# The causal masks of two attention stages: a 32-bit table in place of two bf16 squares

## The chip, the cores and the metric

The program runs on one core of a Trainium2 chip. A core has five engines that run side by side and wait for each other through semaphores: TensorE (PE, matrix products; its loads of the stationary operand are listed apart as PEld), VectorE (DVE), ScalarE (ACT), GpSimd (POOL) and SyncE (SP), which here only issues transfers. The metric is the device time of one execution in microseconds (us).

## The reference

Two decoder layers over 256 tokens of width 1024, all in 32-bit floats. Each layer is a half feed-forward block, a mixer and another half feed-forward block, with a layer norm behind each. The mixer of the first layer is a sparse attention of 16 heads with three branches (compressed, selected, window), that of the second a differential attention of 8 heads with two score maps each. What the change touches is the causal mask, which the reference writes as a choice:

```
    s = jnp.where(okw[None, :, None, None, :], s, NEG)       # first layer, NEG = -1e30
    mask = (kpos[None, :] <= t[:, None])[None, None]         # second layer
    return jax.nn.softmax(jnp.where(mask, s, NEG), axis=-1)
```

At 256 tokens the window and the number of selected blocks cover the whole past, so the selected and the window branch too are plain causal attention.

## The kernel before

Weights are streamed in units of 1 MB through four slots. Every product of a weight matrix is made of three products of "single-pass 32-bit" operands (the kernel's type F32R): high part by high part, high by low and low by high. Five kinds of stage follow each other: feed-forward (four times), the projections into the first attention, its output projection, the projections of shared keys and values, and the query and output projection of the second attention.

The attention runs by jobs. A token tile is 128 queries. A job of tile 0 has two heads and so four score maps of 128 keys; a job of tile 1 has one head and two maps of 256 keys. The first attention (`NSA_JOBS`) has 8 jobs of tile 0 and 16 of tile 1, the second (`DIFF_JOBS`) 4 and 8. The order of the work is written out by hand: in `job_steps` step i issues the scores of job i, the transposes of the probabilities of job i-2 and the product with the values of job i-3. Between the job's parts stand transposes of queries and keys and, in the second attention, pieces of projections.

The mask is added by TensorE: a product of an identity square (stationary operand) with a table that is 0 on and below the diagonal and -1e30 above it (moving operand) is accumulated into the score bank in PSUM. In a job of tile 0 it comes first, over four copies of the table (`masks(4)`, 512 columns; L1872 in `both_maps`, L1720 in `scores`). In a job of tile 1 it comes last, over the second half of both maps (`masks(2)`, 256 columns; L1881, L1727), and its end tells VectorE that the scores are complete (`score_full`); VectorE then takes the row maxima (L1168), ScalarE the exponentials (L797, L810 and L817).

Both squares are cut out of one table of the host, `squares`, which lands in a scratch area during the first feed-forward stage. VectorE copies from it four times, between two splits of weights (L1196 to L1199): the 32-bit identity `id_r`, half of it once more behind it, then the identity and the mask table in bf16, `id_bf` and `diag_bf`. The copies raise `masks_ready`, for which TensorE waits ahead of the fourth unit of the first stage (L1596), and `acc_free`. The same `diag_bf` serves at the start as a square of ones: TensorE multiplies it with itself 40 times (`warm_up`, L1755) while the first weights are under way. The 32-bit `id_r` is also the identity of every transpose in the kernel (L1537), through a view as plain 32-bit float.

Of the kernel before, what the change touches and what calls it, by code (L numbers as in the profile page):

```python
# [19 lines left out]
F32R = mybir.dt.float32r  # L20
BF16 = mybir.dt.bfloat16
# [5 lines left out]
P = 128  # L27
# [204 lines left out]
def build_program(nc, x_in, x_turned, const, squares_in, w_gate_up, w_downs, ln_g, ln_b, w_in, w_out_a,  # L232
                  cmp_pos, cmp_w1, cmp_b1, cmp_w2, w_kv, w_q, lambdas, subln_g, w_out_b, out):
    with ExitStack() as ctx:
        def sb(name, shape, dt=F32, scope=ctx):
            return scope.enter_context(nc.sbuf_tensor(name, shape, dt))

        def sem(name):
            return ctx.enter_context(nc.semaphore(name))
# [12 lines left out]
        w1k = norm_gb[:].rearrange("p a (b h) -> p (a b) h", h=HID)  # L252
        cst = sb("cst", [P, C_COLS])
        id_r = sb("id_r", [P, P + DH], F32R)
        id_bf = sb("id_bf", [P, P], BF16)
        diag_bf = sb("diag_bf", [P, P], BF16)
        pos_sb = sb("pos_sb", [P, 2, CMP_BLOCK // 2])
        b1_sb = sb("b1_sb", [P, 2])
        w2_sb = sb("w2_sb", [P, 2, DH])
# [48 lines left out]
        squares = y[:, 1, 0:2 * P]  # L308
# [25 lines left out]
        aux = ctx.enter_context(nc.psum_tensor("aux", [P, 2, 512], F32))  # L334
# [17 lines left out]
        warm_ready = sem("warm_ready")  # L352
# [11 lines left out]
        acc_free = sem("acc_free")  # L364
# [18 lines left out]
        masks_ready = sem("masks_ready")  # L383
# [27 lines left out]

        ident = id_r[:, 0:P].bitcast(F32)
        swap = id_r[:, DH:DH + P]
        cos2 = cst[:, C_COS:C_COS + 32].rearrange("p (t r) -> p t r", t=TOKS)
        sin2 = cst[:, C_SIN:C_SIN + 32].rearrange("p (t r) -> p t r", t=TOKS)
        cmp_mask = cst[:, C_CMP:C_CMP + 32].rearrange("p (t c) -> p t c", t=TOKS)
# [9 lines left out]
        def bc(ap, *shape):  # L426
            return ap.broadcast_to(list(shape))
# [254 lines left out]
        def _(act):  # L682
# [103 lines left out]
            def exps(kind, jobs, i, base):  # L786

                _, tok, heads, _ = jobs[i]
                width = P * (tok + 1)
                bank = diff_bank[i] if kind == "diff" else score_bank[i % 3]  # L790
                act.wait_ge(max_ready, base + i + 1)
                if i >= 3:
                    act.wait_ge(tr_full, TURN_OF["p", kind, i - 3] + 1)
                k = 0
                for h in heads:
                    for m in range(2):
                        ins = act.activation(probs[:, i % 3, k * width:(k + 1) * width],  # L797
                                             bank[:, k * width:(k + 1) * width], ACT.Exp,
                                             bias=neg_max[:, i % 3, k:k + 1],
                                             accum_out=sums[:, tok, m, h:h + 1])  # L800
                        k += 1
                ins.then_inc(exp_done, 1)
# [168 lines left out]
        def _(dve):  # L971
# [200 lines left out]
            def split_piece(j, k):  # L1172

                part = slice(k * 512, (k + 1) * 512)
                dve.wait_ge(piece_hi, 4 * j + k + 1)
                dve.tensor_tensor(w_lo[:, j, part], raw[:, j, part], w_hi[:, j, part].bitcast(F32),
                                  ALU.subtract).then_inc(piece_lo, 1)

            def turned_low(part):

                kts = slice(2 * part, 2 * part + 2)
                dve.wait_ge(turned_hi, part + 1)
                dve.tensor_tensor(xt_lo[:, kts], x_raw[:, kts], xt_hi[:, kts].bitcast(F32), ALU.subtract)

            dve.memset(diag_bf[:], 1.0).then_inc(warm_ready, 1)
            for j in range(4):
                for k in range(4):
                    if j < 2 and k % 2 == 0:
                        turned_low(2 * j + k // 2)
                    split_piece(j, k)  # L1190
                dve.wait_ge(piece_lo, 4 * (j + 1))
                dve.sem_inc(lo_ready, 1)
                if j == 2:
                    dve.wait_ge(squares_landed, 16)
                    dve.wait_ge(unit_used, 1)
                    dve.tensor_copy(id_r[:, 0:P], squares[:, 0:P])  # L1196
                    dve.tensor_copy(id_r[:, P:P + DH], squares[:, 0:DH]).then_inc(masks_ready, 1)
                    dve.tensor_copy(id_bf[:], squares[:, 0:P]).then_inc(acc_free, 1)
                    dve.tensor_copy(diag_bf[:], squares[:, P:2 * P]).then_inc(masks_ready, 1)  # L1199
            ffn_stage("ffn0", lambda: None)  # L1200


# [13 lines left out]
            for b in range(2):  # L1216
# [5 lines left out]
                for g in range(NSA_GROUPS):  # L1222
                    for r in range(2):
                        rr = slice(r * DH, (r + 1) * DH)
                        lanes = trb[rr, t % 2, g * SEQ:(g + 1) * SEQ].rearrange("p (c l r) -> p c l r", l=8, r=2)
                        for a in range(2):
                            ins = dve.tensor_tensor(
                                blk[rr, b, 8 * a:8 * a + 8, g * N_CMP:(g + 1) * N_CMP],
                                lanes[:, a:a + N_CMP, :, r].rearrange("p c l -> p l c"),
                                bc(pos_sb[rr, b, 8 * a:8 * a + 8].unsqueeze(2), DH, 8, N_CMP), ALU.add)  # L1230
# [15 lines left out]
            for g in range(NSA_GROUPS):  # L1246
                ins = dve.tensor_copy(hid_rep[:, g, :, 0:N_CMP],
                                      bc(hid[:, 1:2, g * N_CMP:(g + 1) * N_CMP], P, 8, N_CMP))
            ins.then_inc(cmp_ready, 1)
            dve.wait_ge(cmp_full, 1)  # L1250
            for r in range(2):
                rr = slice(r * DH, (r + 1) * DH)
                ins = dve.tensor_copy(kcb[rr, :, r, 0:N_CMP],
                                      aux[rr, 0, 64:64 + 2 * N_CMP].rearrange("p (g c) -> p g c", g=2))
# [3 lines left out]
            for g in range(NSA_GROUPS):  # L1258
                ins = dve.tensor_tensor(vcb[:, g], bc(aux[:, 1, 64 + g * DH:64 + (g + 1) * DH].unsqueeze(1), P, 8, DH),
                                        bc(heads8, P, 8, DH), ALU.mult)  # L1260
# [223 lines left out]
        def _(pe):  # L1484
# [223 lines left out]

            def masks(maps):

                return diag_bf[:].unsqueeze(1).broadcast_to([P, maps, P])

            def scores(jobs, i, bank, q_t, key_t):


                _, tok, heads, _ = jobs[i]
                width = P * (tok + 1)
                maps = [(h, m) for h in heads for m in range(2)]
                if tok == 0:
                    pe.matmul(bank.rearrange("p (m c) -> p m c", c=P), id_bf[:], masks(4), start=True, stop=False)  # L1720
                for k, (h, m) in enumerate(maps):
                    for part in range(2):
                        ins = pe.matmul(bank[:, k * width:(k + 1) * width], q_t(h, m)[:, tok * P:(tok + 1) * P],
                                        key_t(h, m, part)[:, 0:width], start=(tok == 1 and k == 0 and part == 0),
                                        stop=(tok == 0 and part == 1 and k == len(maps) - 1))
                if tok == 1:
                    ins = pe.matmul(bank.rearrange("p (m c) -> p m c", m=2)[:, :, P:2 * P], id_bf[:], masks(2),  # L1727
                                    start=False, stop=True)
                ins.then_inc(score_full, 1)

# [21 lines left out]
            def warm_up(n):  # L1752

                for _ in range(n):
                    pe.matmul(aux[:, 0, 0:P], diag_bf[:], diag_bf[:], start=True, stop=True)  # L1755


            pe.wait_ge(warm_ready, 1)
            warm_up(40)
            ffn_stage("ffn0", lambda: None, ("x", "start"), True)  # L1760

# [105 lines left out]
            def both_maps(i):  # L1867

                _, tok, heads, _ = NSA_JOBS[i]
                bank = score_bank[i % 3]  # L1870
                if tok == 0:
                    pe.matmul(bank.rearrange("p (m c) -> p m c", c=P), id_bf[:], masks(4), start=True, stop=False)  # L1872
                for k, h in enumerate(heads):
                    both = bank[:, 2 * k * P:2 * (k + 1) * P] if tok == 0 else bank
                    both = both.rearrange("p (m c) -> p m c", m=2)
                    for part in range(2):
                        ins = pe.matmul(both, nqs[:, h, tok * P:(tok + 1) * P],
                                        nks[:, part, :, h // 8, 0:P * (tok + 1)], start=(tok == 1 and part == 0),
                                        stop=(tok == 0 and part == 1 and h == heads[-1]))
                if tok == 1:  # L1880
                    ins = pe.matmul(both[:, :, P:2 * P], id_bf[:], masks(2), start=False, stop=True)  # L1881
                ins.then_inc(score_full, 1)

            for i, sc, tr, pv in job_steps(NSA_JOBS):
# [114 lines left out]
            for i, sc, tr, pv in job_steps(DIFF_JOBS):  # L1999
# [8 lines left out]
                if sc:  # L2008
                    if i >= 8:
                        pe.wait_ge(exp_done, len(NSA_JOBS) + i - 1)  # L2010
                    elif i >= 4:
                        pe.wait_ge(exp_done, len(NSA_JOBS) + i - 3)
                    scores(DIFF_JOBS, i, diff_bank[i], lambda h, m: dqs[:, map_slot(h, m)],
                           lambda h, m, part: dks[:, part, map_slot(h, m)])
# [107 lines left out]
```

## Time and profile before

| | |
|---|---|
| median of 3 runs | 1018.58 us (1017.99 to 1020.78) |
| the profiled execution, whole | 1017.42 us |
| its span, first to last instruction | 1015.6 us |
| TensorE busy | 998.8 us |
| VectorE, ScalarE, GpSimd busy | 664.5, 469.6, 113.9 us |
| DMA traffic | 181.58 MB, mean 179 GB/s |
| mean granted TensorE clock | 0.998 of full speed |

The profiled execution takes 1.8 us more than its span, which lie before the first and after the last instruction. TensorE's busy time overlaps with itself: matmuls are pipelined, and the recorded duration of one holds its way through the array. What one costs in a row of matmuls is read from the chain that ended last, where each piece is the time by which it moved the end.

### The profile page before, as it was taken

The numbers are of one execution on the slowest core, as the hardware profiler recorded it, in microseconds if no ns is written. First come the engines' busy times: TensorE is split into PE (matmuls) and PEld (weight loads), VectorE is DVE, ScalarE is ACT, GpSimd is POOL, SyncE is SP. The second block draws the span as 40 slices with busy tenths as digits, with TensorE's granted clock in tenths as the row PEclk, the third lists the DMA queues.
The fourth block names the chain that finished last, engine by engine and source line by source line (L and its number), as shares of the span: only waits on it lengthen the run. The fifth ranks groups of instructions, "written<-read, shape, count | busy, mean of one in ns | idle before, by whom it ended". The sixth has DMA issues, their size and how long they took to land.

```text
span 1015.6 us, 13541 instructions
## 1 busy us (share of the span) xinstructions
PE 998.8 (98%) x5374; PEld 849.8 (84%) x5374; DVE 664.5 (65%) x645; ACT 469.6 (46%) x632; POOL 113.9 (11%) x149
## 2 busy tenths in 40 slices
PE   9999999999999999999999999999997999999997
PEld 7888888888888888888888888888886888888885
DVE  5876763765856667773575567773688877677544
ACT  7544433445864443342444343342467655434430
POOL 0020000223920100000022000000036110000000
PEclk9999999999999999999999999999999999999999
DMA  9866554650333755544457655644466366556431
GB/s 336 290 212 221 199 210 169 199 215 1 90 96 103 250 169 192 212 174 166 166 168 255 220 186 185 219 175 165 166 194 138 124 208 207 166 173 215 152 122 42
DMA packets 80060, 181.58 MB, mean 179 GB/s; under 512 B 3392, under 2 KB 9680, under 8 KB 80016
## 3 DMA queue, kind: packets, MB, share of 16 engines
q1 hardware_dynamic: 73312, 170.21, 48.1%
q0 software_dynamic: 6704, 10.76, 3.9%
q8 instruction: 31, 0.51, 0.2%
q14 instruction: 13, 0.11, 0.0%
HBM read 177.81 MB, written 1.05 MB: 176 GB/s over the span
## 4 chain that ended last, share of the span: by engine, by line
PE 94%; DVE 3%; ACT 2%; DMA 1%; issue 0%; POOL 0%; SPq 0%; POOLq 0%; DVEq 0%; ACTq 0%
PE acc L1487 15%; PE acc L1489 15%; PE acc L1488 14%; PE acc L1587 13%; PE aux L1587 7%; PE acc L1589 7%; PE trb L1587 6%; PE aux L1589 4%; PE trb L1537 4%; PE trb L1589 3%; PE acc L1745 1%; PE acc L1605 1%; PE acc L1608 1%; PE acc L1609 1%; PE aux L1789 1%; DMA raw<-ffn_gate_up 1%
## 5 line engine op out<-in xcount | busy, mean ns | idle before, releaser
L983 DVE TENSOR_TENSOR w_lo<-raw,w_hi 128x2048 fp32r<-128x2048 f32 x148 | 336.5, 2283 | 173.1 <-ACT w_hi L689 173.0
L689 ACT ACTIVATE w_hi<-raw 128x2048 fp32r<-128x2048 f32 x148 | 280.4, 1903 | 151.4 <-PE acc L1489 124.3
L1587 PE MATMUL acc<-xt,w_hi 128*128 128x512 f32 x576 | 205.0, 395 | 0.0
L1589 PE MATMUL acc<-xt,w_lo 128*128 128x256 f32 x576 | 161.6, 280 | 0.0
L1487 PE MATMUL acc<-w_hi,ht_hi 128*128 128x512 f32 x352 | 137.0, 389 | 0.0
L1489 PE MATMUL acc<-w_hi,ht_lo 128*128 128x512 f32 x352 | 136.8, 389 | 0.0
L1488 PE MATMUL acc<-w_lo,ht_hi 128*128 128x512 f32 x352 | 136.8, 389 | 0.0
L1587 PEld LDWEIGHTS acc<-xt,w_hi 128*128 128x128 f32 x576 | 108.0, 187 | 25.4
L1487 PE MATMUL acc<-w_hi,xt 128*128 128x512 f32 (+1 forms) x320 | 127.3, 398 | 0.2 <-DVE xt L998 0.2
L1489 PE MATMUL acc<-w_hi,xt 128*128 128x512 f32 (+1 forms) x320 | 123.5, 386 | 0.0
L1488 PE MATMUL acc<-w_lo,xt 128*128 128x512 f32 (+1 forms) x320 | 123.4, 386 | 0.0
L1587 PE MATMUL aux<-xt,w_hi 128*128 128x512 f32 x320 | 114.3, 396 | 0.0
L1589 PEld LDWEIGHTS acc<-xt,w_lo 128*128 128x128 f32 x576 | 108.8, 189 | 0.0
L559 POOL TENSOR_SCALAR rstd<-total 128x1 f32<-128x1 f32 x11 | 11.7, 1065 | 729.2 <-ACT aux L730 729.2
L1587 PE MATMUL trb<-xt,w_hi 128*128 128x512 f32 x256 | 91.0, 395 | 0.0
L1589 PE MATMUL aux<-xt,w_lo 128*128 128x256 f32 x320 | 89.7, 280 | 0.0
L1489 PEld LDWEIGHTS acc<-w_hi,ht_lo 128*128 128x128 f32 x352 | 66.1, 188 | 13.7
L1487 PEld LDWEIGHTS acc<-w_hi,ht_hi 128*128 128x128 f32 x352 | 66.1, 188 | 13.7
L1488 PEld LDWEIGHTS acc<-w_lo,ht_hi 128*128 128x128 f32 x352 | 66.1, 188 | 13.5
L748 ACT ACTIVATE ht_hi<-y 128x512 f32 (+1 forms) x36 | 22.1, 631 | 117.9 <-DVE y L1072 117.5
L1587 PEld LDWEIGHTS aux<-xt,w_hi 128*128 128x128 f32 x320 | 60.0, 188 | 14.3 <-DVE y L1051 0.4
L1589 PE MATMUL trb<-xt,w_lo 128*128 128x256 f32 x256 | 71.8, 280 | 0.0
(234 smaller groups left out, 1315.7 us busy)
## 6 DMA issues: line engine op xcount, KB each, us to landing
raw<-ffn_gate_up SPq DMA_DIRECT2D x84, 1024.0 KB, 5.2
raw<-ffn_w_down SPq DMA_DIRECT2D x44, 1024.0 KB, 4.8
raw<-w_kv SPq DMA_DIRECT2D x8, 1024.0 KB, 6.2
raw<-w_in SPq DMA_DIRECT2D x6, 1024.0 KB, 5.2
raw<-ffn_gate_up SPq DMA_DIRECT2D x16, 256.0 KB, 6.5
raw<-w_out_a SPq DMA_DIRECT2D x4, 1024.0 KB, 6.0
raw<-w_q SPq DMA_DIRECT2D x4, 1024.0 KB, 5.0
raw<-w_out_b SPq DMA_DIRECT2D x4, 1024.0 KB, 5.4
```

What stands on the lines that cost most here:

```text
L559: link(pool.tensor_scalar(rstd[:, tok, 0:1], total[:, tok, 3:4], 1.0 / D, EPS, ALU.mult, ALU.add))
L689: act.activation(w_hi[:, slot, 0:k * c], raw[:, slot, 0:k * c], ACT.Copy).then_inc(hi_ready, 1)
L748: act.activation(ht_hi[:, bass.ds(kt + 2 * part, 2), :], h_nat[:, part].rearrange("p (k s) -> p k s", s=SEQ), ACT.Copy).then_inc(wide_hi, 1)
L983: dve.tensor_tensor(w_lo[:, slot, 0:k * c], raw[:, slot, 0:k * c], w_hi[:, slot, 0:k * c].bitcast(F32), ALU.subtract).then_inc(lo_ready, 1)
L1487: pe.matmul(out_ap, s_hi, hi, start=first, stop=False)
L1488: pe.matmul(out_ap, s_hi, lo, start=False, stop=False)
L1489: return pe.matmul(out_ap, s_lo, hi, start=False, stop=last)
L1537: ins = pe.transpose(trb[:, bank, j * P:(j + 1) * P], b, ident)
L1587: pe.matmul(bank.rearrange("p (a s) -> p a s", a=2), hi[:, k, cols], xt[:, :, kt, :], start=(kt == 0), stop=False)
L1589: ins = pe.matmul(bank[:, 0:SEQ], lo[:, k, cols], xt_hi[:, kt, :], start=False, stop=(kt == KT - 1))
L1605: pe.matmul(bank[tok], x_h[tok], hi[:, k, :], start=(kt == 0), stop=False)
L1608: pe.matmul(bank[tok], x_h[tok], lo[:, k, :], start=False, stop=False)
```

## The change

The two bf16 squares go. A new table `diag_r` holds the mask in the single-pass 32-bit format, and the four mask products take the 32-bit identity `id_r`, which was there already, as their stationary operand. One of four copies on VectorE goes, and `acc_free` is raised by an instruction of its own behind the copy of `diag_r`. The square of ones for the warm-up moves into the first columns of `cst`, an area that the constants fill later, and stays bf16. No instruction of any engine changes its place: TensorE has as many rows as before, in the same order.

```
-        id_bf = sb("id_bf", [P, P], BF16)
-        diag_bf = sb("diag_bf", [P, P], BF16)
+        diag_r = sb("diag_r", [P, P], F32R)
...
+        warm = cst[:, 0:P // 2].bitcast(BF16)
...
-            dve.memset(diag_bf[:], 1.0).then_inc(warm_ready, 1)
+            dve.memset(warm, 1.0).then_inc(warm_ready, 1)
...
                     dve.tensor_copy(id_r[:, 0:P], squares[:, 0:P])
                     dve.tensor_copy(id_r[:, P:P + DH], squares[:, 0:DH]).then_inc(masks_ready, 1)
-                    dve.tensor_copy(id_bf[:], squares[:, 0:P]).then_inc(acc_free, 1)
-                    dve.tensor_copy(diag_bf[:], squares[:, P:2 * P]).then_inc(masks_ready, 1)
+                    dve.tensor_copy(diag_r[:], squares[:, P:2 * P]).then_inc(masks_ready, 1)
+                    dve.sem_inc(acc_free, 1)
...
             def masks(maps):
 
-                return diag_bf[:].unsqueeze(1).broadcast_to([P, maps, P])
+                return diag_r[:].unsqueeze(1).broadcast_to([P, maps, P])
...
                 if tok == 0:
-                    pe.matmul(bank.rearrange("p (m c) -> p m c", c=P), id_bf[:], masks(4), start=True, stop=False)
+                    pe.matmul(bank.rearrange("p (m c) -> p m c", c=P), id_r[:, 0:P], masks(4), start=True, stop=False)
...
                 if tok == 1:
-                    ins = pe.matmul(bank.rearrange("p (m c) -> p m c", m=2)[:, :, P:2 * P], id_bf[:], masks(2),
+                    ins = pe.matmul(bank.rearrange("p (m c) -> p m c", m=2)[:, :, P:2 * P], id_r[:, 0:P], masks(2),
                                     start=False, stop=True)
...
-                    pe.matmul(aux[:, 0, 0:P], diag_bf[:], diag_bf[:], start=True, stop=True)
+                    pe.matmul(aux[:, 0, 0:P], warm, warm, start=True, stop=True)
```

The lines L1872 and L1881 of the first attention are changed in the same way as L1720 and L1727, which are shown.

## Rows read from the trace of the kernel before

**Rows 1.** The page: its first line, and the chain that ended last by engine.

```profile
span 1015.6 us, 13541 instructions
...
PE 94%; DVE 3%; ACT 2%; DMA 1%; issue 0%; POOL 0%; SPq 0%; POOLq 0%; DVEq 0%; ACTq 0%
```

**Rows 2.** Both attentions by window: length, busy us (x instructions), clock, DMA share, GB/s.

```profile
core 0: us, PE busy (x) PEld busy (x) DVE busy (x) ACT busy (x) POOL busy (x), PEclk, DMA share, GB/s
...
244.00:303.00 59.00, 58.39 (x456) 51.02 (x456) 41.46 (x69) 46.49 (x165) 35.69 (x38) 1.00 0.23 73
763.00:804.00 41.00, 34.84 (x234) 29.14 (x233) 36.14 (x79) 30.76 (x120) 18.57 (x21) 1.00 0.41 104
```

**Rows 3.** The chain that ended last, first attention, tile 0: start us, us, what.

```profile
246.49 0.21 PE acc L1872
246.71 0.48 PE acc L1877 x4
...
248.74 0.23 PE aux L1872
```

**Rows 4.** The same chain, first attention, tile 1.

```profile
280.62 0.47 PE acc L1877 x2
281.09 0.12 PE acc L1881
281.21 0.44 PE trb L1537 x4
...
290.42 0.86 PE aux L1850 x2
```

**Rows 5.** The same chain, second attention.

```profile
767.02 0.23 PE acc L1487
...
768.84 0.22 PE acc L1720
...
781.39 0.48 PE acc L1723 x4
781.87 0.12 PE acc L1727
```

**Rows 6.** Lines L1881 and L1877: ns min/median/max, and idle before (us, times).

```profile
L1881 PEld LDWEIGHTS acc<-diag_bf,id_bf x10: 95/97/99, 266.4 to 295.7; 128*128 128x128 bf16 x10
L1881 PE MATMUL acc<-diag_bf,id_bf x10: 283/284/287, 266.4 to 295.7; 128*128 128x256 bf16 x10
...
  issue: 4.4, 16
...
  DVE neg_max L1168: 6.4, 6
...
L1877 PEld LDWEIGHTS acc<-nks,nqs x44: 187/190/192, 246.3 to 295.2; 128*128 128x128 f32 x44
```

**Rows 7.** Timeline around one mask of tile 1: start, us, what, [idle before].

```profile
280.35 0.30 PEld L1877 LDWEIGHTS acc<-nks,nqs 128*128 128x128 f32 x2
280.38 0.71 PE L1877 MATMUL acc<-nks,nqs 128*128 128x512 f32 x2
...
280.93 0.10 PEld L1881 LDWEIGHTS acc<-diag_bf,id_bf 128*128 128x128 bf16 x1 [0.27 <-issue]
280.93 0.28 PE L1881 MATMUL acc<-diag_bf,id_bf 128*128 128x256 bf16 x1
```

**Rows 8.** Timeline of the start: the copies, and who comes after them.

```profile
1.05 3.96 PE L1755 MATMUL aux<-diag_bf 128*128 128x128 bf16 x40 [1.05 <-DVE diag_bf L1185]
...
18.02 0.22 DVE L1198 CAST id_bf<-y 128x128 bf16<-128x128 f32 x1
18.16 0.22 DVE L1199 CAST diag_bf<-y 128x128 bf16<-128x128 f32 x1
...
21.27 0.69 DVE L1176 TENSOR_TENSOR w_lo<-raw,w_hi 128x512 fp32r<-128x512 f32 x1 [1.08 <-ACT w_hi L836]
...
23.02 0.39 PE L1605 MATMUL acc<-w_hi,xt 128*128 128x512 f32 x1
```

More of the change, by code:

```diff
@@ L1871, in both_maps @@
                 if tok == 0:
-                    pe.matmul(bank.rearrange("p (m c) -> p m c", c=P), id_bf[:], masks(4), start=True, stop=False)
+                    pe.matmul(bank.rearrange("p (m c) -> p m c", c=P), id_r[:, 0:P], masks(4), start=True, stop=False)
                 for k, h in enumerate(heads):
@@ L1880, in both_maps @@
                 if tok == 1:
-                    ins = pe.matmul(both[:, :, P:2 * P], id_bf[:], masks(2), start=False, stop=True)
+                    ins = pe.matmul(both[:, :, P:2 * P], id_r[:, 0:P], masks(2), start=False, stop=True)
                 ins.then_inc(score_full, 1)
```

## The prediction, made before the changed kernel ran

> **What bounds the kernel now.** I read the page first, to see whose time the end is made of: 94% of the chain that ended last is TensorE's [rows 1]. So a matmul that gets longer or shorter can count one for one, if it lies on the chain. The change touches matmuls in two places only, so I next looked at these by window: in the first attention TensorE is busy 58.39 of 59.00 us, in the second 34.84 of 41.00, both at a granted clock of 1.00, which is the higher of its two levels, 2.4 GHz [rows 2]. The first is TensorE's alone; in the second VectorE (36.14 us busy) bounds stretches as well. Then I read the chain piece by piece inside both windows, because the recorded duration of a matmul (284 ns for a mask of 256 columns [rows 6]) holds its way through the array and not what it costs in a row of others. In the chain a mask of 512 columns costs 0.21 to 0.23 us [rows 3, 5] and one of 256 columns 0.12 [rows 4, 5].
>
> From that comes a first bound. There are 12 masks of 512 columns (8 jobs and 4) and 24 of 256 (16 and 8). At 0.22 and 0.12 us they make 12 x 0.22 + 24 x 0.12 = 5.5 us, 0.54% of the time, if every one lies on the chain. The change replaces these products and does not remove them, so what it can do is some part of that sum.
>
> **The change part by part.**
>
> *The moving operand, 12 times 512 columns.* The nearest rows for 512 columns in the single-pass 32-bit format are the projection products between the attention's jobs, 0.23 us each [rows 5], against 0.21 to 0.23 for the bf16 mask [rows 3, 5]. The difference is 0.00 to +0.02 us; I take the middle of the rows, 0.23 - 0.22 = +0.01, and get 12 x 0.01 = +0.1 us (bounds 0 and +0.24).
>
> *The moving operand, 24 times 256 columns.* Four 32-bit score products of 256 columns take 0.48 us, 0.12 each [rows 3, 5]. The mask behind them takes 0.12 too [rows 4, 5]. I put this at 0, with bounds of -0.01 and +0.01 for each, the resolution of the rows: -0.24 to +0.24 us.
>
> *The stationary operand.* Loading the bf16 identity takes 97 ns, loading a 32-bit square 190 [rows 6], so each of the 36 loads gets 93 ns longer. I cost that at nothing, and the work that hides it is the matmul ahead of it. The first piece of evidence is that every 32-bit product in these rows has a load of this length, and still costs 0.12 us at 256 columns and 0.23 at 512 [rows 3, 5], less than or about as much as the load itself: loads run beside matmuls. The second is what stands ahead of a mask. In a job of tile 1 it is a 32-bit product of 512 or 256 columns [rows 4, 5], in one of tile 0 mostly a group of transposes, whose loads are 32-bit squares too and which cost 0.44 us for four, 0.11 each [rows 4]. If the cover were gone, the price would be 36 x 0.093 = 3.3 us; I keep it as the upper bound.
>
> The Trainium skill has a rule that speaks against the change: on the page "TensorE: Matmul & The Clock Gate", section "Weight-path perf modes — Fast Weight Load (FWL) and DoubleRow", loads of 128 columns in a type that is not 32-bit are read faster, by about a factor of two as measured there, and 32-bit loads win nothing. The trace agrees on the load itself, 97 against 190 ns [rows 6]. Going by the rule alone, with every load on the path, the sum would be +3.4 us; going by the chain it is about +0.1.
>
> *A gap that could close.* Ahead of every bf16 load in a job of tile 1 the load's own row is idle, 4.4 us in 16 loads, about 0.27 each [rows 6, 7], and the chain of waits puts it down to nothing. A 32-bit load might start in that gap. But it is a gap of the loads and not of the array: in the chain the two products and the mask lie end to end, 280.62 + 0.47 = 281.09, and the transposes start at 281.09 + 0.12 = 281.21 [rows 4]. So closing it gives nothing, or at the very most the hundredth of a microsecond that I allowed above.
>
> *VectorE.* One copy goes. The second of the pair started 0.14 us after the first [rows 8], so VectorE reaches the splits behind it about 0.14 us sooner. These wait for ScalarE's high parts: ahead of the last of them VectorE stood idle 1.08 us [rows 8]. `masks_ready` is raised by 18.38 us at the latest (18.16 + 0.22), and TensorE comes to the unit that asks for it at 23.02, 4.6 us later [rows 8]. Raising `acc_free` by an instruction of its own costs VectorE something that no row here prices alone; it is bounded by the 0.14 us that the copy gives back and by that slack of 4.6 us. Term: 0.
>
> *The warm-up.* The ones are of the same shape and type and written by the same engine at the same place; the 40 products start when they are there, at 1.05 us, as before [rows 8]. Term: 0. The transfer that fills `cst` waits for the eighth used unit, far behind the warm-up.
>
> **The sum.** +0.1 + 0 + 0 + 0 = +0.1 us on the profiled execution: 1017.42 + 0.1 = 1017.5 us. The median of the three runs stands 1.16 us above that execution, so in its terms 1018.6; I put the forecast between, at 1018.4 us, since four executions of the same program spread from 1017.42 to 1020.78. A measurement of this kernel can tell about 0.3%, 3.1 us, from no change.
>
> **The rivals.**
>
> *1. The longer loads come out on the path (slower).* TensorE would have to wait 0.093 us for each of 36 loads: 1018.4 + 3.3 = 1021.7 us. It decides only if nearly every mask is hit, since 3.1 us is the limit. For it: the bf16 load was not started ahead of its turn (the 0.27 us idle), so loads of the identity may be kept from running ahead for a reason other than their type; and a tile-0 mask that follows a wait has nothing ahead of it to hide behind. Against it: 32-bit loads ahead of L1877 and L1723 are hidden in the very same jobs [rows 3 to 5]. If only the masks behind a wait are hit, a handful of them, it is 0.3 to 0.5 us and not to be seen. The rule of the Trainium skill on fast loads, named above, speaks for this rival too.
>
> *2. The 32-bit mask takes two passes (slower).* The values product L1850, whose operands are plain 32-bit floats and not of the single-pass type, costs 0.86 / 2 = 0.43 us for 512 columns [rows 4]. At that rate the masks would gain 12 x (0.43 - 0.22) = 2.5 and 24 x (0.215 - 0.12) = 2.3 us: 1018.4 + 4.8 = 1023.2 us. For it: the identity is used elsewhere as plain 32-bit float. Against it: in the mask products both operands are given in the single-pass type, as in the projections at 0.23 us.
>
> *3. The gap ahead of the mask's load was array time (faster).* Then 4.4 us in the first attention come back: 1018.4 - 4.4 = 1014.0 us. Against it: the end-to-end pieces of [rows 4], which leave no room, as worked out above. Any gain of shorter masks ends, besides, at the 5.5 us that they cost in all.
>
> *4. A gain on the way to VectorE.* VectorE waited 6.4 us in six places for the mask of tile 1 [rows 6]. Each mask that ends 0.01 us sooner gives 0.06 us in all; this is no case of its own.
>
> **Chances.** My forecast, no change that can be measured, 0.87; rival 1 in full 0.04; rival 2 0.03; rival 3 0.03; another cause that the rows don't show, 0.03, split between no matter and either side. From these: faster by over 0.3% 0.04, within 0.3% 0.88, slower by over 0.3% 0.08. The range goes from 1016.9 to 1021.3 us: the spread of single executions, 1017.4 to 1020.8, widened at either side by 0.5 us, the sum of the upper bounds of the two terms (0.24 + 0.24). It leaves rivals 1 to 3 outside, 1 in 10 together.
>
> **What the changed profile would show.** Load rows of L1872, L1881, L1720 and L1727 at about 190 ns and no longer at 97, and no idle time of 0.27 us ahead of them in tile 1. Chain pieces of L1872 and L1720 at 0.23 us and of L1881 and L1727 at 0.12. A window of the first attention that keeps its length to within half a microsecond. Two casts of `squares` into `id_r` and one into `diag_r`, and TensorE's first product of the fourth unit at 23.0 us as before. I would be wrong if the mask pieces of the chain were 0.2 us or more at 256 columns (two passes), if an idle piece stood ahead of each mask (exposed loads), or if the span moved in a stretch that holds no mask at all.

## The result, and the profile after

| | before | changed |
|---|---|---|
| median | 1018.24 us (1016.34 to 1020.78, 14 runs) | 1020.08 us (1017.09 to 1021.76, 14 runs) |
| ratio | | 1.0018, 95% interval 1.001 to 1.0026 |
| profiled execution, whole | 1017.42 us | 1020.36 us |
| its span | 1015.6 us | 1018.4 us |

The median lies in the range that was given, and below the 0.3% that counted as no change; but it is 1.84 us up, with an interval that leaves no change out, where +0.1 us was worked out. The profiled executions differ by 2.9 us. So the question is where 2 to 3 us come from, when all masks together cost 5.5.

First the masks themselves. The instructions of L1881 in the changed kernel (ns min/median/max), with who waited for them:

```profile
L1881 PEld LDWEIGHTS acc<-diag_r,id_r x10: 187/188/188, 267.4 to 296.3; 128*128 128x128 f32 x10
L1881 PE MATMUL acc<-diag_r,id_r x10: 277/280/282, 267.6 to 296.5; 128*128 128x256 f32 x10
...
  DVE neg_max L1168: 7.3, 7
```

The load of the identity went from 97 to 188 ns, as forecast; the idle time that [rows 6] list ahead of it, 4.4 us in 16, is gone. The timeline of PEld around one mask of tile 1 shows why:

```profile
281.37 0.30 PEld L1877 LDWEIGHTS acc<-nks,nqs 128*128 128x128 f32 x2
281.71 0.19 PEld L1881 LDWEIGHTS acc<-diag_r,id_r 128*128 128x128 f32 x1
281.94 0.47 PEld L1537 LDWEIGHTS trb<-id_r,norm_gb 128*128 128x128 f32 x4
```

The 32-bit load starts 0.23 us ahead of its product, which starts at 281.94, beside the products that still run; the bf16 load started together with its product [rows 7]. The chain that ended last says what it is worth (start us, us, what):

```profile
247.54 0.23 PE acc L1872
...
281.64 0.46 PE acc L1877 x2
282.10 0.12 PE acc L1881
282.22 0.44 PE trb L1537 x4
...
771.55 0.23 PE acc L1720
...
797.81 0.12 PE aux L1727
```

These are the pieces of [rows 3 to 5] at 0.23 and 0.12 us, as forecast: 0.01 to 0.02 us more at 512 columns, and at 256 the two score products and the mask take 0.58 us where they took 0.59. Two pieces of the chain are longer. The first mask of the second attention follows a wait, so no product runs ahead of it; before, and then in the changed kernel:

```profile
765.21 0.13 issue
765.34 0.38 PE acc L1720
```

```profile
767.83 0.13 issue
767.96 0.47 PE acc L1720
```

Here the longer load does lie on the path, and costs 0.09 us. The other piece is a mask of 256 columns in a stretch of the changed kernel at the lower clock (last section), where the four score products ahead of it are longer too:

```profile
784.54 0.85 PE acc L1723 x4
785.39 0.23 PE acc L1727
```

Nothing here adds up to 2 us.

So the time must come from a stretch without masks. The feed-forward stages have a long one: the "wide" products (`wide_unit`, L1587 and L1589), which turn by turn put 512 and 256 columns through TensorE, 288 pairs in each of four stages. For the products of 256 columns that go into `acc`, the view by line gives the first and the last start in us ("to"). Before, one row for each stage:

```profile
L1589 PE MATMUL acc<-xt,w_lo x144: 277/280/287, 31.7 to 129.4; 128*128 128x256 f32 x144
...
L1589 PE MATMUL acc<-xt,w_lo x144: 277/281/284, 352.6 to 451.6; 128*128 128x256 f32 x144
...
L1589 PE MATMUL acc<-xt,w_lo x144: 278/280/284, 582.3 to 679.5; 128*128 128x256 f32 x144
...
L1589 PE MATMUL acc<-xt,w_lo x144: 277/281/284, 848.9 to 948.0; 128*128 128x256 f32 x144
```

and in the changed kernel:

```profile
L1589 PE MATMUL acc<-xt,w_lo x144: 277/281/284, 31.0 to 130.5; 128*128 128x256 f32 x144
...
L1589 PE MATMUL acc<-xt,w_lo x144: 277/281/284, 353.4 to 452.4; 128*128 128x256 f32 x144
...
L1589 PE MATMUL acc<-xt,w_lo x144: 277/281/284, 583.2 to 682.2; 128*128 128x256 f32 x144
...
L1589 PE MATMUL acc<-xt,w_lo x144: 277/281/284, 851.8 to 950.8; 128*128 128x256 f32 x144
```

The four stretches last 97.7, 99.0, 97.2 and 99.1 us before, and 99.5, 99.0, 99.0 and 99.0 after: the first and the third got 1.8 us longer, 3.6 together. Between the stretches lie the attentions: from the first to the second 223.2 us before and 222.9 after (with the first attention's 24 masks), from the third to the fourth 169.4 and 169.6 (with the second's 12). The first stretch begins 0.7 us sooner. That is the whole difference: 3.6 - 0.7 - 0.3 + 0.2 = 2.8 us, and the part that holds the masks is -0.1.

What is longer in such a stretch shows in the chain. Eleven pairs of the first stage before:

```profile
57.89 0.23 PE aux L1587
58.12 0.12 PE aux L1589
...
61.71 0.23 PE acc L1587
```

and of the same stage in the changed kernel:

```profile
57.95 0.24 PE aux L1587
58.19 0.12 PE aux L1589
...
61.84 0.23 PE acc L1587
```

(61.71 - 57.89) / 11 = 347 ns a pair before, (61.84 - 57.95) / 11 = 354 after. The instructions, their shapes and their order are the same, TensorE waits for nobody, and the granted clock is 1.00, its higher level, in both. A stage runs from its second unit to its end in one of these two rhythms, and 272 pairs x 6.7 ns are 1.8 us. Both executions already have it: the second and fourth stage ran in the slow rhythm in either.

### The profile page after: what moved, and what is told of

It reads as the page before. It is cut to its first block, busy times and chain, and to the rows that moved or that the text cites. A ratio compares the mean times of both kernels' runs of the same rounds, so it can differ in the third digit from the quotient of the medians.

```text
span 1018.4 us, 13541 instructions
## 1 busy us (share of the span) xinstructions
PE 1003.1 (98%) x5374; PEld 855.9 (84%) x5374; DVE 663.2 (65%) x644; ACT 469.6 (46%) x632; POOL 113.7 (11%) x149
## 4 chain that ended last, share of the span: by engine, by line
PE 94%; DVE 3%; ACT 1%; issue 0%; DMA 0%; POOL 0%; POOLq 0%; SPq 0%; DVEq 0%; ACTq 0%
PE acc L1487 15%; PE acc L1489 14%; PE acc L1488 14%; PE acc L1587 13%; PE aux L1587 7%; PE acc L1589 7%; PE trb L1587 6%; PE aux L1589 4%; PE trb L1537 4%; PE trb L1589 3%; PE acc L1745 1%; PE acc L1608 1%; PE acc L1605 1%; PE acc L1609 1%; PE aux L1789 1%; PE acc L1877 1%
## 5 line engine op out<-in xcount | busy, mean ns | idle before, releaser
L1587 PE MATMUL acc<-xt,w_hi 128*128 128x512 f32 x576 | 206.8, 399 | 0.0
L1589 PE MATMUL acc<-xt,w_lo 128*128 128x256 f32 x576 | 161.8, 281 | 0.0
L1587 PEld LDWEIGHTS acc<-xt,w_hi 128*128 128x128 f32 x576 | 108.2, 188 | 27.0
L1587 PE MATMUL aux<-xt,w_hi 128*128 128x512 f32 x320 | 115.1, 399 | 0.0
L1589 PEld LDWEIGHTS acc<-xt,w_lo 128*128 128x128 f32 x576 | 108.8, 189 | 0.0
L1587 PE MATMUL trb<-xt,w_hi 128*128 128x512 f32 x256 | 91.9, 399 | 0.0
L1589 PE MATMUL aux<-xt,w_lo 128*128 128x256 f32 x320 | 89.8, 281 | 0.0
L1587 PEld LDWEIGHTS aux<-xt,w_hi 128*128 128x128 f32 x320 | 60.1, 188 | 14.8
L1589 PE MATMUL trb<-xt,w_lo 128*128 128x256 f32 x256 | 71.9, 281 | 0.0
```

What stands on the lines that cost most here:

```text
L1587: pe.matmul(bank.rearrange("p (a s) -> p a s", a=2), hi[:, k, cols], xt[:, :, kt, :], start=(kt == 0), stop=False)
L1589: ins = pe.matmul(bank[:, 0:SEQ], lo[:, k, cols], xt_hi[:, kt, :], start=False, stop=(kt == KT - 1))
```

## The experiments

Four readings were to be told apart: that a stage draws its rhythm anew in each execution ("two rhythms"), that the masks cost the time after all, that the copy saved on VectorE shifts the draw, and that the change moves the odds in another way.

**1 and 2: another order of the wide products.** In both kernels, a bank's four products of 512 columns first and its four of 256 behind them:

```
                     for k in range(4):
                         kt = 4 * half + k
                         pe.matmul(bank.rearrange("p (a s) -> p a s", a=2), hi[:, k, cols], xt[:, :, kt, :],
                                   start=(kt == 0), stop=False)
+                    for k in range(4):
+                        kt = 4 * half + k
                         ins = pe.matmul(bank[:, 0:SEQ], lo[:, k, cols], xt_hi[:, kt, :], start=False, stop=(kt == KT - 1))
```

> The kernel before, with one edit in the wide feed-forward products: the four products of 512 columns of a bank come first and the four of 256 columns behind them, in place of 512 and 256 by turns. The same products, another order of the sum. Theory of two rhythms: in the traces a pair of 512 and 256 columns takes either 346.7 or 353.4 ns for a whole feed-forward stage, two stages of four were slow before and all four after, and 286 pairs x 6.7 ns = 1.9 us is the whole difference; an order without the turns has one rhythm only, so all four stages should take the same time per pair, and runs spread less: about 1016.6 - 2 x 1.9 = 1012.8 us if that rhythm is the fast one, about 1020.2 us if it is the slow one. Theory of the masks (the 32-bit masks cost the 1.8 us, the rhythm is a by-product): the stages may still differ, nothing certain for this kernel alone; it is the base for the next.

> The changed kernel with the same edit of the wide products as in the run before this one. Two rhythms: the same time as that run to within 0.5 us, since nothing is left that the change could tip. Masks: 1.8 us more than that run, as 1020.08 against 1018.24.

Measured: bf16 masks 1017.04 us (1016.64 to 1018.17, 11 runs), 32-bit masks 1016.89 us (1016.30 to 1018.55, 11 runs). The spread fell from some 5 us to 2 and the difference is -0.15 us. The first, second, third and fourth stage with 32-bit masks, in the same view as above (the line has another number):

```profile
L1591 PE MATMUL acc<-xt,w_lo x144: 278/281/284, 31.4 to 129.4; 128*128 128x256 f32 x144
...
L1591 PE MATMUL acc<-xt,w_lo x144: 278/281/284, 353.0 to 450.6; 128*128 128x256 f32 x144
...
L1591 PE MATMUL acc<-xt,w_lo x144: 278/281/284, 582.0 to 679.6; 128*128 128x256 f32 x144
...
L1591 PE MATMUL acc<-xt,w_lo x144: 278/281/284, 849.2 to 946.8; 128*128 128x256 f32 x144
```

97.6 to 98.0 us for each stage, and 97.6 to 98.1 with bf16 masks: one rhythm, 351 ns a pair, neither of the old two. Without the draw the change costs nothing that 11 runs a side can show, and not 1.8 us. The level itself came out at neither of the two that I had named, because the order has a price of its own.

**3 and 4: VectorE's copies.** The changed kernel with a fourth copy, and the kernel before without it:

```
+                    dve.tensor_copy(id_bf[:], squares[:, 0:P]).then_inc(acc_free, 1)      # run 3, nothing reads it
                     dve.tensor_copy(diag_r[:], squares[:, P:2 * P]).then_inc(masks_ready, 1)
-                    dve.sem_inc(acc_free, 1)
```

```
-                    dve.tensor_copy(id_bf[:], squares[:, 0:P]).then_inc(acc_free, 1)      # run 4
                     dve.tensor_copy(diag_bf[:], squares[:, P:2 * P]).then_inc(masks_ready, 1)
+                    dve.sem_inc(acc_free, 1)
...
+            dve.tensor_copy(id_bf[:], ident)        # behind the first feed-forward stage
```

> The changed kernel with the fourth copy on VectorE put back (into a square that nothing reads), which again raises acc_free: 32-bit masks, but VectorE's work at the start as before. If the saved copy shifts the start of the first wide stretch and with it the odds of its rhythm: levels as before, median near 1018.2 us, the first stage fast more often. If the masks cost the time, or the odds hang on the masks' timing: median near 1020.1 us.

> The kernel before with bf16 masks, but the bf16 identity is copied only after the first feed-forward stage and acc_free is raised by an instruction of its own: VectorE's work at the start as in the changed kernel. If the saved copy sets the odds: median near 1020.1 us with all four stages slow in most runs. If the masks cost the time or set the odds: median near 1018.2 us.

Measured: 1019.52 us (11 runs) and 1019.31 us (12 runs), beside 1018.64 us for 35 runs of the kernel before on that chip; ratios 1.0004 (0.9995 to 1.0013) and 1.0005 (0.9994 to 1.0015). Neither foretold level came: both kernels have runs near 1018.2 and near 1020.2 in about equal number. The saved copy does not set the rhythm; a smaller shift of its odds these few runs can't exclude. In run 3's trace the first stage was slow although VectorE's work was that of before, and the third was fast with 32-bit masks:

```profile
L1590 PE MATMUL acc<-xt,w_lo x144: 277/281/284, 31.0 to 130.5; 128*128 128x256 f32 x144
...
L1590 PE MATMUL acc<-xt,w_lo x144: 277/280/284, 583.2 to 680.4; 128*128 128x256 f32 x144
```

In run 4's trace, with bf16 masks, all four stages were slow, the third from 583.3 to 682.3 us. So the type of the masks does not set the rhythm either.

**5, 6 and 11: the two kernels once more, unchanged.**

> The kernel before, unchanged, for a second trace, beside the next run on the same chip. If the rhythm of a wide stage is drawn anew in each execution: the stages that are fast (346.7 ns per pair) need not be the first and third as in the first trace, and the times stand in steps of 1.8 to 1.9 us (near 1016.5, 1018.4 and 1020.2). If the rhythm belongs to the stage: the first and the third fast again.

> The changed kernel, unchanged, for a second trace on the same chip as the run before this one. If the change moves the odds of the rhythm: again 4 slow stages in most runs, median near 1020.1 us against about 1018.4 for the kernel before. If the odds hang on the chip or the hour and not on the change: median within 0.5 us of the kernel before in this call.

> The changed kernel, unchanged, a third time, to tell whether its odds of the slow rhythm differ from those of the kernel before. If the first comparison (1020.08 against 1018.24) was the luck of the draw on that chip: within 0.8 us of the kernel before, with runs at 1016.5 as well as at 1020. If the change moves the odds: most runs near 1020.

Measured: the kernel before 1018.17 us in both its series on that chip (10 and 30 runs); the changed kernel 1018.73 us (12 runs, 1015.88 to 1021.15), ratio 1.0004 (0.9991 to 1.0018); on a third chip 1018.25 us (12 runs) against 1018.30 (23 runs), ratio 0.9997 (0.9985 to 1.0008). The stages of the kernel before in its second trace:

```profile
L1589 PE MATMUL acc<-xt,w_lo x144: 277/281/284, 30.8 to 130.2; 128*128 128x256 f32 x144
...
L1589 PE MATMUL acc<-xt,w_lo x144: 277/281/284, 353.4 to 452.4; 128*128 128x256 f32 x144
...
L1589 PE MATMUL acc<-xt,w_lo x144: 277/280/284, 583.1 to 680.3; 128*128 128x256 f32 x144
```

and of the changed kernel in its second:

```profile
L1589 PE MATMUL acc<-xt,w_lo x144: 277/280/284, 31.1 to 128.8; 128*128 128x256 f32 x144
...
L1589 PE MATMUL acc<-xt,w_lo x144: 277/281/284, 351.8 to 450.9; 128*128 128x256 f32 x144
...
L1589 PE MATMUL acc<-xt,w_lo x144: 277/281/284, 581.5 to 680.6; 128*128 128x256 f32 x144
```

The first stage of the same program before was fast in the first trace (97.7 us) and slow in the second (99.4); that of the changed kernel slow (99.5) and then fast (97.7). The third was 97.2 and 97.2 before, 99.0 and 99.1 after; in the changed kernel's third trace both were slow. So the draw is made in each execution. Only these two stages were seen both ways: the second and the fourth were slow, 99.0 to 99.2 us, in all nine traces of kernels that take 512 and 256 columns by turns. That fits the levels of the times, near 1016.5, 1018.3 and 1020.1 us for two, one or none of the two stages fast; four fast stages would give about 1012.8, and the lowest of the 150 runs of the two unchanged kernels took 1015.88 us.

**8 and 12: one transpose more.** It is written over by the next one and shifts the entry into the wide unit by about 0.11 us in each stage; in the changed kernel (8) and in the kernel before (12):

```
                 def turn_h(tok):
                     pe.wait_ge(acc_free, e0 + tok + 1)
-                    turn(("h", stage, tok), [h_nat[:, tok, j * P:(j + 1) * P] for j in range(4)])
+                    blocks = [h_nat[:, tok, j * P:(j + 1) * P] for j in range(4)]
+                    if tok == 1:
+                        t = TURN_OF["h", stage, 1]
+                        if t >= 2:
+                            pe.wait_ge(tr_free[t % 2], t // 2)
+                        pe.transpose(trb[:, t % 2, 0:P], blocks[0], ident)
+                    turn(("h", stage, tok), blocks)
```

> The changed kernel with one transpose more (its block is written once more by the transpose behind it) directly ahead of the wide unit that follows the turned activations, 0.11 us of TensorE in each of four stages. If where the first pair falls against TensorE's own grid decides the rhythm: the odds change at once, all four stages in one rhythm in most runs, either near 1020.2 + 0.4 or, if fast, near 1016.6 - 3.7 + 0.4 = 1013.3 us. If the rhythm hangs on other engines' traffic: the odds stay, median 0.4 us above the changed kernel.

> The kernel before (bf16 masks) with the extra transpose ahead of the wide unit, which with 32-bit masks left runs between 1018.3 and 1019.5 us without steps. If the extra transpose pins the rhythms whatever the masks: 1018.8 us, equal to that run within 0.5 us, and without steps. If the masks cost 1.8 us: 1017.0 us.

Measured: 32-bit masks 1018.78 us (1018.33 to 1019.51, 11 runs), bf16 masks 1019.50 us (1018.68 to 1022.04, 12 runs). The first two stages of run 8, then of run 12:

```profile
L1589 PE MATMUL acc<-xt,w_lo x144: 274/280/284, 30.8 to 128.5; 128*128 128x256 f32 x144
...
L1589 PE MATMUL acc<-xt,w_lo x144: 277/281/284, 351.5 to 450.6; 128*128 128x256 f32 x144
```

```profile
L1589 PE MATMUL acc<-xt,w_lo x144: 274/280/284, 31.2 to 128.9; 128*128 128x256 f32 x144
...
L1589 PE MATMUL acc<-xt,w_lo x144: 277/281/284, 352.0 to 451.2; 128*128 128x256 f32 x144
```

The first stage is fast in both traces (97.7 us), the others slow, and in run 8 the steps are gone: 11 runs lie within 1.2 us, where 12 runs of the changed kernel on the same chip spread over 5.3. I had expected all four stages in one rhythm; it is one rhythm for each stage. With 32-bit masks, then, a tenth of a microsecond more at the entry, on TensorE alone, changed the draw. With bf16 masks this isn't shown: run 12 missed what I expected, came out 0.7 us above run 8 and spread over 3.4 us, on another chip. In the one trace of each the wide stretches are the same, so there it isn't the rhythm. From the third to the fourth stretch run 12's trace takes 170.6 us against 169.8, and the granted clock is 0.50 from 784 to 790 us, against 0.96 in run 8 (0.95 and 0.75 in the 6 us ahead). What spread the other runs is open. The sign is against the masks' theory, which asked for 1.8 us less.

**7, 9 and 10: 16 and 16.** A whole unit's 16 products of 512 columns first, then its 16 of 256, in the changed kernel (7, 10) and in the kernel before (9):

```
                 for b, bank in enumerate(banks):
...
                     for k in range(4):
                         kt = 4 * half + k
                         pe.matmul(bank.rearrange("p (a s) -> p a s", a=2), hi[:, k, b * P:(b + 1) * P], xt[:, :, kt, :],
                                   start=(kt == 0), stop=False)
+                for b, bank in enumerate(banks):
+                    for k in range(4):
+                        kt = 4 * half + k
+                        ins = pe.matmul(bank[:, 0:SEQ], lo[:, k, b * P:(b + 1) * P], xt_hi[:, kt, :], start=False,
+                                        stop=(kt == KT - 1))
```

> The changed kernel with all 16 products of 512 columns of a wide unit first and its 16 of 256 columns behind them. In the grouped kernel a group of four and four took 1397 ns, 10 ns over four fast pairs (4 x 346.7 = 1386.8). If that is the price of one switch of size and back, 16 and 16 take 16 x 346.7 + 10 = 5557 ns, 347.3 per pair, and the time falls by 4 x 286 x (349.3 - 347.3) ns = 2.2 us under the grouped kernel's 1016.9, to 1014.7 us, with no steps among its runs. If the stretch of 256 columns is slower by itself (118 or more in place of 117 ns): no lower than the grouped kernel.

> The kernel before (bf16 masks) with the wide units grouped by 16 and 16, the form that ran at 1013.85 us with 32-bit masks. If the change itself costs nothing once no stage can fall into the slow rhythm: 1013.9 us, within 0.5 us of the next run. If the masks cost the 1.8 us: 1012.0 us, 1.8 us below the next run.

> The changed kernel with the wide units grouped by 16 and 16, again, on the same chip as the run before this one. Two rhythms: equal to that run to within 0.5 us. Masks: 1.8 us above it.

Measured: 1013.85 us (1013.38 to 1014.95), 1014.13 us (1013.53 to 1015.45) and 1013.82 us (1013.25 to 1015.78), 6 runs each; the ratio of the best to the kernel before is 0.9955 (0.994 to 0.9971). In the chain of run 7 a unit of 16 pairs takes 67.51 - 61.95 = 5.56 us, as worked out:

```profile
61.95 1.84 PE trb L1586 x8
63.78 1.81 PE acc L1586 x8
65.60 0.95 PE trb L1591 x8
66.55 0.96 PE acc L1591 x8
67.51 1.84 PE trb L1586 x8
```

With no stage free to fall into the slow rhythm, bf16 and 32-bit masks on one chip differ by 0.31 us, the 32-bit ones ahead and inside the spread of either. Run 7 came out 0.85 us lower than foretold because I took the grouped kernel's pairs too short: in run 2's chain twenty groups of four pairs take 86.18 - 58.12 = 28.06 us, 351 ns a pair, not 349.3. This form beats both kernels, by 4.2 to 4.9 us on the same chips.

## Why the prediction was right and wrong

- **What bounds the kernel, and the 5.5 us that the masks cost in all**: right. TensorE's chain, and masks at 0.23 and 0.12 us after the change, but for the two pieces shown above.
- **The moving operand at 512 columns, +0.1 us (0 to 0.24)**: right in size, 0.23 against 0.21 to 0.23. **At 256 columns, 0**: right; score products and mask together lost 0.01 us.
- **The longer load, costed at nothing**: right but for one mask. In tile 1 of the first attention it starts 0.23 us ahead of its product. The rule of the Trainium skill (page "TensorE: Matmul & The Clock Gate", section "Weight-path perf modes — Fast Weight Load (FWL) and DoubleRow") holds for the load, 188 ns against 97, and next to nothing of it reached the path: the stretches with the masks changed by -0.3 and +0.2 us, not by +3.3. The exception is the case that rival 1 named, "a tile-0 mask that follows a wait has nothing ahead of it to hide behind": 0.38 us became 0.47. The prediction's 0.21 to 0.23 us had left out that piece of 0.38. It was also wrong that "mostly" transposes stand ahead of the masks of tile 0; they do in five of the twelve cases, products in the others. Rival 1 in full is out, and so are rival 2 (a mask of 256 columns at 0.12 us is one pass) and rival 3 (the gap closed and gave 0.01 us a mask).
- **VectorE and warm-up, 0**: right. TensorE reached the fourth unit at 22.52 us, half a microsecond sooner than before. That did not come from the change: ScalarE could take the third piece of weights at 7.83 us in place of 8.31, because its transfer ended sooner, and at 7.59 in the second trace of the kernel before.
- **Where it failed: the step from the sum to the measured time.** I took the spread of four executions, 1017.42 to 1020.78, as noise around one time ("I put the forecast between"). It is a sum of draws: the first and the third wide stage each take 1.8 us more or not, and the changed kernel's profiled execution had drawn both slow, the one before both fast. The trace of before held a sign of it, 97.2 and 97.7 us for two stages and 99.0 and 99.1 for two others with the same instructions, and I hadn't compared the four. The last sign that I named for a wrong prediction came true: the span moved in stretches that hold no mask at all. No term of the sum stood for such a stretch; it fell under the "another cause that the rows don't show", to which I gave 0.03. That the median lay in the range says little, since 1016.9 to 1021.3 us holds nearly all the draws.
- **What stays of the 1.84 us**: in that comparison 10 of 14 runs of the changed kernel lay above 1019.5 us and 3 of 14 of the kernel before. In the two later ones it was 6 of 24 against 12 of 63 (run 5 with them), and the ratios hold 1 in their intervals. With the rhythm fixed by another order the change is worth -0.15 and -0.31 us. So the change as such costs nothing that these runs can tell. Why the draw fell so unevenly in the first comparison stays open: chance, or a shift of the odds by the change. Over all runs of the two unchanged kernels it was 16 of 38 against 28 of 112, so a small shift isn't excluded. What in TensorE makes the two rhythms, and what at the entry chooses, is not settled either; that a shift of the entry changes the draw was shown with 32-bit masks (run 8), that it is a phase was only argued.

## What to carry to other kernels

Where the runs of an unchanged program come in steps, find the steps in the trace before a change is judged by less than one of them: compare repeated stretches of the same instructions with each other, inside one trace. A change that costs nothing by its own rows is best tested in a form of the kernel in which the other source of steps is gone. The longer load of the stationary operand, 188 ns in place of 97, cost nothing to be seen here where products or transposes ran ahead of it, and 0.09 us behind a wait; so in this kernel the masks' format was free to choose.

## What the runs showed of the hardware that was not expected

- The same alternating stream of 512 and 256 columns on TensorE, at the same clock and with no wait, settles for 0.1 ms at 347 or at 354 ns a pair. In the first and the third stage that is drawn anew in each execution, in the second and fourth it was 354 in every trace. Grouped 4 and 4 it takes 351 ns in every stage, grouped 16 and 16 5.56 us / 16 = 348.
- In tile 1 the bf16 load of 128 columns did not start ahead of its product (280.93 us for both), the 32-bit load, twice as long, did (281.71 and 281.94); the shorter one gained nothing by being short there. Behind a wait it did, 0.38 against 0.47 us.
- In the second attention of the changed kernel the granted clock fell to its lower level for some 3.4 us, after a stretch in which TensorE was busy for 3.46 of 6.00 us; in the trace of before it did not, though TensorE was busy for 3.58 of 6.00 us there. The windows of the changed kernel:

```profile
778.00:784.00 6.00, 3.46 (x25) 2.91 (x24) 5.83 (x14) 3.81 (x18) 2.79 (x6) 0.95 0.68 225
784.00:790.00 6.00, 5.15 (x32) 4.66 (x32) 4.18 (x14) 5.69 (x26) 1.04 (x1) 0.77 0.00 2
```

  The clock stands behind the busy times, 0.95 and 0.77. The interval from the third to the fourth wide stretch, which holds it, is 0.2 us longer than before. The fall is in all eight traces with 32-bit masks and in two of the six with bf16 masks (runs 4 and 12): from 774 to 800 us the granted clock is 0.93, or 0.87 in run 12, and 1.00 in the other four. Whether the change has a part in that was not tested.
